# First block's experts: the down matrices issued by ScalarE on a queue of its own

## The diff under test

SyncE keeps gate's and up's blocks, with the same waits. ScalarE issues the down blocks through its own queue: down of experts 0 and 1 at the stage's start, and down of expert e + 2 behind the copy of expert e + 1's gate product, with the wait for the slot that SyncE had. ScalarE's loop, which had one expert a turn, now has eight, as the other engines' loops do, with its last seven steps written out.

```diff
@@ -1642,7 +1642,8 @@
                 def _(sp):
                     for b in range(3, n_slots):
                         w, e = block_at(b)
-                        sp.dma_start(mat(b, w), src[w][e]).then_inc(loaded[b], 16)
+                        if w != "down":
+                            sp.dma_start(mat(b, w), src[w][e]).then_inc(loaded[b], 16)
                     sp.wait_ge(again, again_at * 48 + 48)
                     for b in range(3):
                         sp.sem_inc(loaded[b], 16)
@@ -1650,11 +1651,15 @@
                     with sp.Fori(0, turns) as it:
                         for b in range(n_slots, n_slots + per):
                             w, e = block_at(b)
+                            if w == "down":
+                                continue
                             sp.wait_ge(used[b % n_slots], it * (per // n_slots) + b // n_slots)
                             sp.dma_start(mat(b, w), src[w][bass.ds(it * per_turn + e, 1)].rearrange("o p k f -> p (o k) f")
                                          ).then_inc(loaded[b % n_slots], 16)
                     for b in range(n_slots + per * turns, n_blocks):
                         w, e = block_at(b)
+                        if w == "down":
+                            continue
                         sp.wait_ge(used[b % n_slots], b // n_slots)
                         sp.dma_start(mat(b, w), src[w][e]).then_inc(loaded[b % n_slots], 16)
                     for b in range(3):
@@ -1772,26 +1777,43 @@
                 def _(act):
                     act.sem_inc(dkept, 1)
 
+                    def load_down(it, e):
+                        b = at["down", e]
+                        if b >= n_slots:
+                            act.wait_ge(used[b % n_slots], it * (3 * per_turn // n_slots) + b // n_slots)
+                        act.dma_start(mat(b, "down"), src["down"][bass.ds(it * per_turn + e, 1)].rearrange("o p k f -> p (o k) f")
+                                      ).then_inc(loaded[b % n_slots], 16)
+
                     def gates(it, e):
-                        act.wait_ge(qmade, it * 2 + (2 * e + 1))
+                        act.wait_ge(qmade, it * (2 * per_turn) + (2 * e + 1))
                         act.activation(by_row(gq), ps[:, 0, :].rearrange("p (j f) -> p f j", f=4), ACT.Copy).then_inc(gkept, 1)
 
                     def silu(it, e):
-                        act.wait_ge(tmade, it + (e + 1))
+                        act.wait_ge(tmade, it * per_turn + (e + 1))
                         act.activation(gs, ps[:, 2, 0:4 * CAP], ACT.Silu).then_inc(silud, 1)
 
                     def keep_down(it, e):
                         for h in range(2):
-                            act.wait_ge(dmade, it * 2 + (2 * e + h + 1))
+                            act.wait_ge(dmade, it * (2 * per_turn) + (2 * e + h + 1))
                             act.activation(yq[:, 4 * h:4 * h + 4, :], ps[:, 3, :].rearrange("p (o c) -> p o c", c=P), ACT.Copy).then_inc(dkept, 1)
+                    load_down(0, 0)
+                    load_down(0, 1)
                     act.wait_ge(x0made, 1)
                     act.activation(xe[0][:, 0:4, :], ps[:, 0, :].rearrange("p (k s) -> p k s", k=4), ACT.Copy).then_inc(x0kept, 1)
                     gates(0, 0)
                     silu(0, 0)
-                    with act.Fori(0, last) as it:
-                        gates(it, 1)
-                        keep_down(it, 0)
-                        silu(it, 1)
+                    with act.Fori(0, turns) as it:
+                        for e in range(per_turn):
+                            gates(it, e + 1)
+                            load_down(it, e + 2)
+                            keep_down(it, e)
+                            silu(it, e + 1)
+                    for e in range(turns * per_turn, last):
+                        gates(0, e + 1)
+                        if e + 2 < N_EXP:
+                            load_down(0, e + 2)
+                        keep_down(0, e)
+                        silu(0, e + 1)
                     keep_down(0, last)
 
                 @block.vector
```

## What the kernel has to compute

```python
out = jnp.zeros_like(tok)
for e in range(N_EXPERTS):                      # 32 experts, D_MODEL 1024, D_EXPERT 512, float32
    a = jax.nn.silu(tok @ w_gate[e]) * (tok @ w_up[e])
    out = out + combine[:, e:e + 1] * (a @ w_down[e])
```

## Baseline

| | us |
|---|---|
| time, median of 3 (lowest, highest) | 2553.67 (2548.48, 2562.42) |
| profiled execution: its time, and the span of its trace | 2551.8, 2549.9 |
| TensorE busy over the span | 2098.6 (82%) |
| VectorE, ScalarE busy over the span | 793.8 (31%), 362.7 (14%) |
| first SyncE issue of this stage | 900.82 |
| quarters (L1696), busy on TensorE, 1024 matmuls | 124.3 |
| down (L1729), busy on TensorE, 512 matmuls | 68.2 |
| scatter (L1738), busy on TensorE, 512 matmuls | 128.7 |

### Its profile

One profiled execution on the slowest core, in us unless ns is written; L12 is line 12 of the kernel. 1 busy time (PEld: TensorE's weight loads), 2 busy tenths in 40 slices (PEclk: granted clock), 3 DMA queues, 4 the chain that ended last, 5 costly groups with the idle time before them and its releaser, 6 DMA issues. The chain is left out here.

```text
span 2549.9 us, 26730 instructions
## 1 busy us (share of the span) xinstructions
PE 2098.6 (82%) x10680; PEld 1344.3 (53%) x10680; DVE 793.8 (31%) x1656; ACT 362.7 (14%) x612; POOL 131.6 (5%) x201
## 2 busy tenths in 40 slices
PE   6989988976999788889886897789896677777776
PEld 3467477434888645555453445458785433333333
DVE  3366356566532221111112246640212510000002
ACT  1122122002210111111112111111101110000001
POOL 0013005001000000000000100220000000000000
PEclk9999989987999889999998898989998698988887
DMA  8240240240574289999998111004233289999992
GB/s 299 100 164 13 99 165 10 99 165 1 198 266 163 102 362 429 428 431 430 430 430 336 37 66 66 1 11 149 99 113 109 96 347 423 423 429 430 429 415 83
DMA packets 112091, 564.01 MB, mean 221 GB/s; under 512 B 11053, under 2 KB 17905, under 8 KB 86901
## 3 DMA queue, kind: packets, MB, share of 16 engines
q1 hardware_dynamic: 111598, 562.69, 54.7%
q10 hardware_dynamic: 407, 0.13, 0.0%
HBM read 561.75 MB, written 1.05 MB: 221 GB/s over the span
## 5 line engine op out<-in xcount | busy, mean ns | idle before, releaser
L649 PE MATMUL ps<-arena 128*128 128x256 f32 (+1 forms) x2880 | 822.9, 447 | 43.5 <-PEq L336 15.7
L649 PEld LDWEIGHTS ps<-arena 128*128 128x128 f32 x2880 | 550.1, 192 | 307.4 <-issue 246.4
L2561 PE MATMUL ps<-arena 128*32 128x512 f32 x1024 | 145.3, 691 | 96.5 <-DMA arena<-in_w_e_up 83.6
L2561 PEld LDWEIGHTS ps<-arena 128*32 128x32 f32 x1024 | 30.7, 117 | 195.4 <-issue 137.6
L1696 PE MATMUL ps<-arena 128*32 128x512 f32 x1024 | 124.3, 602 | 9.1 <-issue 9.0
L1738 PE MATMUL ps<-arena 128*128 128x256 f32 x512 | 128.7, 407 | 0.7 <-ACT arena L1786 0.7
L589 DVE SCALAR_TENSOR_TENSOR arena<-arena 128x512 f32<-128x512 f32 x168 | 123.8, 751 | 4.6
L2667 DVE COPY arena<-ps 128x1024 f32<-128x1024 f32 x16 | 19.6, 1225 | 337.2 <-PE ps L2561 337.2
L1738 PEld LDWEIGHTS ps<-arena 128*128 128x128 f32 x512 | 102.2, 205 | 16.4 <-ACT arena L1786 1.6
L1729 PE MATMUL ps<-arena 128*32 128x512 f32 x512 | 68.2, 603 | 32.0 <-ACT arena L1786 22.7
L2596 PE MATMUL ps<-arena 128*32 128x512 f32 x512 | 67.8, 641 | 17.3 <-issue 9.4
(11 more groups left out here) (399 smaller groups left out, 2298.9 us busy)
## 6 DMA issues: line engine op xcount, KB each, us to landing
arena<-in_w_gate SPq DMA_DIRECT2D x34, 2048.0 KB, 25.5
arena<-in_w_in SPq DMA_DIRECT2D x33, 2048.0 KB, 7.6
arena<-in_w_up SPq DMA_DIRECT2D x33, 2048.0 KB, 27.5
arena<-in_w_down SPq DMA_DIRECT2D x32, 2048.0 KB, 23.3
arena<-in_w_e_gate SPq DMA_DIRECT2D x32, 2048.0 KB, 17.8
arena<-in_w_e_up SPq DMA_DIRECT2D x32, 2048.0 KB, 22.5
arena<-in_w_e_down SPq DMA_DIRECT2D x32, 2048.0 KB, 13.0
arena<-in_w_ada SPq DMA_DIRECT2D x12, 2048.0 KB, 9.2
```

Of the source, the lines that this page charges most:

```text
L649: ins = pe.matmul(self.ps[:, n % NBANK, 0:cols], lhsT(w, k), rhs(w, k), start=k == 0, stop=k == kt - 1)
L2561: ins = pe.matmul(ps[q * CAP:(q + 1) * CAP, n, :], xs[par][:, 4 * h + q, :], mat[slots[h]][:, q, n * 512:(n + 1) * 512], start=h == 0, sto ...
```

## Timing with the edit

The kernel needs nearly the same time, 0.36% more.

| | before | after |
|---|---|---|
| median of 20 runs, us | 2551.68 (2541.21 to 2564.41) | 2563.46 (2551.87 to 2570.64) |
| profiled execution: its time, span, us | 2551.8, 2549.9 | 2566.58, 2564.8 |
| SyncE's first issue in the stage, us | 900.82 | 903.88 |
| SyncE's first issue behind the stage (ctx_2), us | 1374.92 | 1384.68 |
| the stage between the two, us | 474.1 | 480.8 |

The ratio is 1.0036, with a 95% interval of 1.002 to 1.0051: 5 to 13 us more. One trace of each kernel divides the difference: 3.1 us before the stage, 6.7 us in it, 5.1 us behind it. The last of these isn't shown to be an effect of the change: the eight traces of this study, of six kernels, have 1166.0 to 1181.2 us behind the stage, and one of a kernel that issues all blocks on SyncE has 1180.0 us.

The account below looks back on a forecast made before the run. DMA engines (14.63 us per expert's three blocks) and TensorE (14.16 us) were taken as nearly equal bounds. No cost for issues and about 2 us for late up blocks and the tail led to 2555 us, range 2546 to 2568.

Parts of the forecast that it names:

- within 0.5%: Whole kernel: the time stays within 0.5% of the kernel before; chance 0.83, against 0.05 faster and 0.12 slower.
- a lower rate of two queues: Block stream of the stage: two queues in turn move 3% less over about 465 us, 14 us more, giving 2568 us.
- An issue on ScalarE costs nothing on the path: ScalarE behind its gate copy: one issue takes 0.33 us, with over 2 us to the next copy, so no cost.
- Two queues move as much as one: DMA engines in the stage: they stay full at 430 GB/s, as the change removes no byte.
- Down lands early, gate and up late: Landing in the stage: down after about 10 us; gate and up overtaken by about two down blocks, 9.8 us.
- About 2 us in all: Stage: worst up blocks 1 or 2 us late now and then; up block last at the end, an expert's tail behind.
- lateness doesn't add up: Stage, expert to expert: since the DMA engines stay full, an up block's 1 or 2 us of lateness doesn't accumulate.

## Afterwards

### Why the forecast of "within 0.5%" held, and which term of its sum was too small

The time rose by a ratio of 1.0036 (1.002 to 1.0051); 2555 us was forecast, and 2563.46 us measured, within 2546 to 2568. Some of that was luck: the rise was 11.8 us where about 2 were forecast, the interval reaches past 0.5%, and the range went up to 2568 us for a lower rate of two queues, which didn't come. The main cause is the order in which the weight blocks land. Down blocks on a queue of their own overtake gate's and up's, so the last block that the stage waits for is an up block with a whole expert's work behind it (21.6 us, against 9.3 us behind the down block that came last before), and the stage takes 480.8 us instead of 474.1. With the down blocks of only the last six experts put back into SyncE's order the stage took 474.3 us, in two traces, though ScalarE still issued the other 26.

**An issue on ScalarE costs nothing on the path: right for the stage.** It takes 0.34 us, and the copy behind it waits the same 3.05 us for the down product. With ScalarE's eight-step loop and no issue on it the kernel's ratio was 1.0001, and with 26 issues on it the stage took 474.3 us.

**Two queues move as much as one: right.** 430 GB/s at a DMA share of 1.01, in both traces. The way to the slower side that was feared, a lower rate, isn't there. The Trainium skill's page "DMA: Bandwidth & Descriptors" says under "Issuing engines are not separate DMA queues" that transfers from different engines run on the same 16 DMA engines and interleave, and that issuing from several saves only issue time. The trace agrees: 430 GB/s from one issuing engine as from two, and no time was saved in the stage.

**Down lands early, gate and up late: right, and the sizes roughly so.** Down was forecast to land after about 10 us; it took 13.9. The worst up block was forecast at 29.0 + 9.8 = 38.8 us against 37.2 available; the worst took 38.6 us in the loop and 39.6 us behind it, and the stage's median was 36.6 instead of 27.5. A down block has nothing of its own queue ahead of it, while the up blocks wait behind each other and share the engines with it. The Trainium skill's page "DMA: Bandwidth & Descriptors" states under "Queues, rings and completion order" that each DMA engine takes turns between the rows that have work; the trace agrees, as the last down block, issued at 1346.61 us behind the last up block's 1325.61, lands ahead of it, at 1361.7 us against 1362.9.

**"About 2 us in all" for late up blocks and the longer tail: this term was too small; it measured 6.7 us, and 6 us in a second trace.** The argument was that the DMA engines stay full, so lateness doesn't add up. They do stay full. But slack is used up wherever TensorE is the quicker of the two. Three blocks need 14.63 us. TensorE's experts take 14.16 us at the full clock, and the last four only 13.17 us (10.96 between the products that follow each other, and 2.21), because they prepare no rows for a later group. Each of those gains 1.46 us on the blocks, and the 37.2 us that an up block has from issue to use in the middle are 34.4 at the end (1318.84 to 1353.21 in the kernel before). Before, the last up block landed at 1318.84 + 31.2 = 1350.0 us, 3.2 us ahead of its product, and the last to land was a down block at 1359.8 us, 5.8 us ahead of its own, with 9.3 us of work from that product to the end. After the change the last up block lands at 1325.61 + 37.3 = 1362.9 us, its product starts at 1363.04 us, and 21.6 us follow. The forecast saw the longer tail but didn't set the landing of the last up block against the start of its product, which from the rates would be 93 blocks of 4.88 us, 453.8 us after the first issue at the earliest, where TensorE wanted it at 452.4. It landed at 1362.9 - 903.88 = 459.0 us. That is also when the last down block landed before (1359.8 - 900.82), so the 93 blocks take the same time in both orders, 5 us more than the rate of the middle gives, and 459.0 + 21.6 us is the new length of the stage.

**The loss need not look like waiting.** In a second trace of the same kernel the waits put down to up blocks were 2.7 us, not 10.1 (both with the usual 0.29 us before each product). TensorE's granted clock fell behind them (0.86 between 1290 and 1350 us, against 0.97 in the first trace, before the change, and with the last six down blocks in order), and TensorE came to its last up product 460.0 us after the first issue, where the block had landed at 456.7 us. So in this trace nearly all of the loss is work at half clock. Both traces need over 480 us for the stage; the kernel with the last six down blocks in order shows neither the long waits nor the lower clock, and needs 474.3 us in both of its traces. Whether a wait brings the lower clock wasn't tried.

**Issuing down later doesn't help either.** With each down block issued one expert later, the last up product came 5.6 us sooner, but the last down block then landed only at 1372.5 us, 3.1 us after TensorE was ready, and the stage took 479.8 us.

**What the forecast had no term for: 3 us ahead of the stage.** The trace of the change reaches the stage 3.1 us later, by program that the change doesn't touch. The granted clock from 640 to 670 us is 0.89 instead of 1.00. Where the kernel before has one stretch of 3.4 us at half clock (1.2 instead of 2.4 GHz), at 633 to 637 us, the change has three, at 622 to 626, 639 to 643 and 646 to 650 us (first trace; within 2 us of this in the others). All five traces of kernels with 26 or more ScalarE issues in the stage had the three (first issue at 903.6 to 905.0 us); the kernel before, the one with none and the one with two had only one (900.8, 901.9 and 897.4 us). Why is open. It is reproducible and worth 0.13%, so 6.3 us of the stage and 3.3 us ahead of it make 9.6 us or 0.38%, against measured ratios of 1.0036 and 1.0046. The 5.1 us that the first pair of traces differs by behind the stage lies within what traces differ by there (1166.0 to 1181.2 us); no run shows it to be an effect of the change.

### What to carry to other kernels

A queue of its own is a place in the order, not bandwidth: when the DMA engines are full, as here, what one queue's blocks gain in landing time the other queue's lose. Before splitting a stream of blocks, set each block's landing against its use at the end of the stream, where the last block to land should be the one with the least work behind it, and where the consumer may be quicker than in the middle. If only early issue is wanted, split the steady part and keep the last few blocks in the order of use; here that gave the whole stage back.

### What was not expected of the hardware

- Two executions of one kernel spent the same 6 us in different ways: one in 10.1 us of waits put down to up blocks, the other in 2.7 us of them and a granted clock of 0.86 where the first had 0.97 (1290 to 1350 us). Whether the wait brought the lower clock wasn't tried.
- Stretches at half clock came and went with the program over 250 us before its first changed instruction ran: three of 3.4 us instead of one, in five traces of five. What of the program brings them is open.
- A 2048 KB block that has a queue to itself beside a full one lands after 13.9 us (median; 10.9 at least), not after two blocks' 9.8 us.
